# Small buffers moved in front of x, so that the operand buffers share one offset modulo 128 bytes

### What does this kernel compute?

```python
def first_block(x, ...):                      # two layers
    for l in range(DEPTH):
        h = rmsnorm(x, pre_norm_g[l])
        proj = h @ w_in[l]                    # 1024 x 10,944 columns
        (u, v, z_a, c_q, c_kv, k_rope, z_b, x_c, z_c,
         g_a, g_b, g_c) = jnp.split(proj, cuts, axis=-1)
        y_a = gmlp_spatial(u, v, ...) * jax.nn.silu(z_a)
        y_b = mla_attention(c_q, c_kv, k_rope, ...) * jax.nn.silu(z_b)
        y_c = rg_lru(x_c, ...) * jax.nn.silu(z_c)
        merged = (jax.nn.sigmoid(g_a) * (y_a @ w_proj_a[l])
                  + jax.nn.sigmoid(g_b) * (y_b @ w_proj_b[l])
                  + jax.nn.sigmoid(g_c) * (y_c @ w_proj_c[l]))
        x = x + rmsnorm(merged @ w_out[l], post_norm_g[l])
    return x

def second_block(x, p, ...):                  # two layers
    for i in range(DEPTH):
        x = x + (pool_mixer(...) if i < N_A else nsa_attention(...))
        x = x + conv_ffn(rmsnorm_2(x, norm_ffn[i]), ffn_up[i], ..., ffn_down[i])
        gate = jax.nn.sigmoid(rmsnorm_2(x, norm_ple[i]) @ ple_gate[i])
        x = x + gate * (p[i] @ ple_proj[i])
    return rmsnorm_2(x, norm_final)
```

### Which lines change?

Seven small buffers (st, cell, sink, decay, dt1, sm, ln) are allocated in front of x instead of behind diag and hf. In whole multiples of 32 bytes they take 64, 32, 32, 96, 320, 256 and 32 bytes per partition, 832 in all. The buffers x, h_hi, h_lo, m, w_hi, raw, w_lo, diag and hf, which are each a multiple of 1024 bytes long, move from 32 to 96 bytes behind a multiple of 128. The overlays begin where they began, 96 bytes behind a multiple of 128. No instruction changes but for its addresses.

```diff
         cst = sb("cst", [P, NCONST])
         par = sb("par", [P, 7 * P])
+        st = sb("st", [P, 10])
+        cell = sb("cell", [P, 1])
+        sink = sb("sink", [P, 8])
+        decay = sb("decay", [P, L, LT])
+        dt1 = sb("dt1", [P, 4, L, LT])
+        sm = sb("sm", [P, 4, 16])
+        ln = sb("ln", [P, 8])
         x = sb("x", [P, TT, D])
         h_hi = sb("h_hi", [P, KT, TOK], F32R)
         h_lo = sb("h_lo", [P, KT, TOK], F32R)
...
         raw = [landing[f"raw{b}"] for b in range(RING)]
         w_lo = [sb(f"w_lo{b}", [P, PIECE], F32R) for b in range(RING)]
         diag = sb("diag", [P, TT, P])
-        st = sb("st", [P, 10])
-        cell = sb("cell", [P, 1])
-        sink = sb("sink", [P, 8])
         hf = sb("hf", [P, 2, TOK])
-        decay = sb("decay", [P, L, LT])
-        dt1 = sb("dt1", [P, 4, L, LT])
-        sm = sb("sm", [P, 4, 16])
-        ln = sb("ln", [P, 8])
```

### What did one profiled run look like?

The page is one execution under the profiler, slowest core; times in us unless marked ns, Lnnn a source line. Parts: engine busy times, 40 slices in busy tenths (PEclk is TensorE's granted clock), DMA queues, the critical chain, the costliest instruction groups (busy, mean ns, idle before and its releaser), DMA issues.

```text
span 1499.5 us, 23159 instructions
## 1 busy us (share of the span) xinstructions
PE 1458.7 (97%) x9357; PEld 1321.4 (88%) x9357; DVE 1048.9 (70%) x1575; ACT 873.6 (58%) x1512; POOL 84.6 (6%) x138
## 2 busy tenths in 40 slices
PE   7999999999999999999999999999899999999997
PEld 7998999788789989897887899998799878999886
DVE  6736669886666446698876778874666664888745
ACT  6465756564464656575544666654583554666545
POOL 9100000006000000000000000000000000000000
PEclk9999999999999999999999999999999999999999
DMA  7624476566656244665675446666535104665553
GB/s 240 184 60 148 113 226 183 181 185 196 190 152 171 78 121 140 198 183 179 187 228 184 155 146 211 211 188 191 156 103 150 36 1 134 189 183 183 176 176 112
DMA packets 188922, 240.99 MB, mean 161 GB/s; under 512 B 19054, under 2 KB 133922, under 8 KB 188816
## 3 DMA queue, kind: packets, MB, share of 16 engines
q1 hardware_dynamic: 182944, 228.66, 50.7%
q0 software_dynamic: 5776, 10.82, 2.5%
q10 hardware_dynamic: 96, 0.03, 0.0%
HBM read 238.42 MB, written 1.05 MB: 160 GB/s over the span
## 4 chain that ended last, share of the span: by engine, by line
PE 87%; DVE 6%; ACT 3%; DMA 2%; issue 2%; POOL 0%; DVEq 0%; POOLq 0%
PE bank L607 25%; PE bank L610 25%; PE bank L611 25%; PE bank L803 2%; DVE w_lo L1770 1%; PE bank L1136 1%; PE bank L730 1%; ACT T L1711 1%; PE bank L741 1%; DMA raw<-in_mla_w_ukv 1%; PE bank L1093 1%; DMA raw<-in_w_out 1%; PE bank L1050 1%; ACT w_hi L1240 1%; PE bank L1122 1%
## 5 line engine op out<-in xcount | busy, mean ns | idle before, releaser
L1770 DVE TENSOR_TENSOR w_lo<-raw,w_hi 128x1024 fp32r<-128x1024 f32 (+2 forms) x452 | 521.8, 1172 | 250.1 <-ACT w_hi L1240 247.6
L1240 ACT CAST w_hi<-raw 128x1024 fp32r<-128x1024 f32 (+2 forms) x452 | 450.9, 1007 | 281.8 <-DMA raw<-in_w_in 117.8
L607 PE MATMUL bank<-h_hi,w_hi 128*128 128x256 f32 (+1 forms) x1640 | 465.7, 284 | 1.2 <-issue 1.2
L610 PE MATMUL bank<-h_lo,w_hi 128*128 128x256 f32 (+1 forms) x1640 | 463.9, 283 | 0.0
L611 PE MATMUL bank<-h_hi,w_lo 128*128 128x256 f32 (+1 forms) x1640 | 463.7, 283 | 0.0
L607 PEld LDWEIGHTS bank<-h_hi,w_hi 128*128 128x128 f32 (+1 forms) x1640 | 313.3, 191 | 1.7 <-issue 1.5
L610 PEld LDWEIGHTS bank<-h_lo,w_hi 128*128 128x128 f32 (+1 forms) x1640 | 313.3, 191 | 0.1
L611 PEld LDWEIGHTS bank<-h_hi,w_lo 128*128 128x128 f32 (+1 forms) x1640 | 313.3, 191 | 0.0
L607 PE MATMUL bank<-w_hi,h_hi 128*128 128x512 f32 (+1 forms) x464 | 176.8, 381 | 1.0 <-issue 1.0
L611 PE MATMUL bank<-w_hi,h_lo 128*128 128x512 f32 (+1 forms) x464 | 175.6, 378 | 0.0
L610 PE MATMUL bank<-w_lo,h_hi 128*128 128x512 f32 (+1 forms) x464 | 175.5, 378 | 0.0
(11 more groups left out here) (357 smaller groups left out, 2137.0 us busy)
## 6 DMA issues: line engine op xcount, KB each, us to landing
raw<-in_w_in SPq DMA_DIRECT2D x160, 512.0 KB, 3.8
raw<-in_ffn_up SPq DMA_DIRECT2D x88, 512.0 KB, 3.6
raw<-in_ffn_down SPq DMA_DIRECT2D x40, 512.0 KB, 4.2
raw<-in_w_proj_a SPq DMA_DIRECT2D x16, 512.0 KB, 3.6
raw<-in_w_proj_b SPq DMA_DIRECT2D x16, 512.0 KB, 3.6
raw<-in_w_proj_c SPq DMA_DIRECT2D x16, 512.0 KB, 3.7
raw<-in_w_out SPq DMA_DIRECT2D x16, 512.0 KB, 3.7
raw<-in_ple_gate SPq DMA_DIRECT2D x16, 512.0 KB, 4.0
```

What stands on the lines that cost most here:

```text
L607: first = pe.matmul(out_, lh, rh, start=start, stop=False)
L610: pe.matmul(out_, lh, rl, start=False, stop=False)
L1240: act.copy(w_hi[b][:, 0:size], raw[b][:, 0:size]).then_inc(sems["hi_done"], 1)
L1770: dve.tensor_tensor(w_lo[b][:, 0:size], raw[b][:, 0:size], w_hi[b][:, 0:size].bitcast(F32), ALU.subtract).then_inc(sems["w_split"], 1)
```

### How fast was the old version?

| | before |
|---|---|
| time, median of three runs (range) | 1509.5 us (1508.65 to 1509.81) |
| the profiled execution: time, span | 1501.28 us, 1499.5 us |
| TensorE matmul busy | 1458.7 us, 97% |
| TensorE weight load busy | 1321.4 us, 88% |
| VectorE busy | 1048.9 us, 70% |
| ScalarE busy | 873.6 us, 58% |
| mean granted clock of TensorE | 0.994 |
| HBM read | 238.42 MB |

### Did it help?

Run time stayed within half a per cent, down by 0.4%.

The changed kernel took 1501.81 us (median; 1493.57 to 1505.24), beside 1507.97 us (1500.96 to 1511.95) for the kernel before. The ratio is 0.996 with an interval of 0.9946 to 0.9974, so the gain is 0.26 to 0.54%, or 3.9 to 8.1 us. Both medians are of 20 executions; the 1509.5 us of the first three lies 1.5 us higher.

A forecast was written before the change was run, and what follows sets the result against it. The prediction took TensorE to bound the kernel: 7.5 us gained on wide matmuls less 2.4 us lost on narrow ones, net about 5 us, gave 1504 us. It stated 1503.0 us, range 1486 to 1512.

The forecast's parts named there:

- TensorE sets the time: Whole kernel: TensorE is 87% of the chain of waits, so only faster or slower streaming of matmuls reaches the end.
- VectorE takes no part: VectorE's 1024-wide operation: 1223 ns from buffers at 32 bytes, 1222 ns at 96, so the offsets do not matter to it.
- 1,248 wide matmuls times 6 ns: Products with y, yc, ya, yb, p and c as stationary operand: each matmul loses 6 ns, 7.5 us gained.
- 600 narrow (256-wide) matmuls times 4 ns: Matmuls streaming c or the second block's h from the overlays: they lose a 4 ns advantage, 2.4 us lost.
- the forecast sum: Whole kernel: 7.5 us gained and 2.4 us lost, net about 5 us gained, 1504 us.
- streamed h stays at 283 ns: The 4,848 matmuls with streamed h: duration unchanged at 283 ns.
- rival by which the streamed operand's offset alone counts: The 4,848 streamed-h matmuls would gain 4 ns each, another 19 us, down to 1486 us; no separate chance given.
- the one by which an offset of 96 costs the stationary operand by itself: 1,248 wide matmuls with h pay 6 ns, the 4,848 pay 1 to 2 ns: 1518 us; no separate chance given.
- The 1518 us: Whole kernel: time given for the strongest way to the slower side; the slower side as a whole had chance 0.20.
- the prediction's own sum of 1504: Whole kernel: time after the net gain of about 5 us; the prediction then stated 1503.0 us.
- the order of the operands: Matmul operands at unequal offsets: one order in memory takes 4 ns less, the other 6 ns more, than equal offsets.
- The modulus of 128: Buffer offsets in all matmul pairs: counted behind a multiple of 128 bytes, 32 against 96, and equal after the change.

### Why the prediction came out, and where a step missed

The main cause: a matmul's time depends on the distance in memory between its streamed and its stationary operand, and the change made that distance a multiple of 256 bytes for the 512-wide matmuls that stream weights past y, yc, ya, yb or p, activations in the overlay region, as stationary operand. They fell from 395 to 389 ns. It is the pairing that counts: with the weights and the overlays both moved by 64 bytes, at an unchanged distance, the kernel took 1506.01 us beside 1506.39 and these matmuls stayed at 395; with a single buffer of 64 bytes moved in front of x, which makes the distance 768 bytes, they took 389 and the kernel 1499.43 us beside 1508.75.

Point by point:

- That TensorE sets the time, so a few nanoseconds per matmul reach the end, held: the chain of waits is 87% TensorE before and after.
- That VectorE takes no part held: its 1024-wide subtraction took 1223 ns before and 1222 ns after.
- The gain was put at 1,248 wide matmuls times 6 ns, 7.5 us. The busy times give 7.4: 3.3 with y (three lines of 69.6 us, now 68.5), 1.3 with yc, 1.2 each with ya and yb, 0.3 with p and 0.1 with c.
- The loss was put at 600 narrow (256-wide) matmuls times 4 ns, 2.4 us: those that stream c or the second block's h, both in the overlays. It was 1.9: 1.0 with c (30.6 + 29.0 + 29.0 us, now 30.9 + 29.3 + 29.4) and 0.9 with the second block's h, which has 64 matmuls a line and not about 104 (18.4 + 17.8 + 17.8 us in the stretch around 1160 us, now 18.7 + 18.1 + 18.1). The term was too large in its count and, at 3 ns with c, in its size.
- Net 5.5 us by these rows, 3.9 to 8.1 by the times; the forecast sum was about 5. All rows of streamed h together rose by 1.9 us (459.1 + 457.2 + 457.1, now 459.8 + 457.8 + 457.7); the 1.0 beyond the second block's h fell on pairs whose distance is the same before and after, part of it around 1100 us, where the granted clock was 0.94 instead of 0.97.
- That streamed h stays at 283 ns held for the h of the front buffers, because h and the weights moved together. The rival by which the streamed operand's offset alone counts, with 19 us more, fell with it; the trace before spoke against it already, with 389 and 395 ns for weights streamed from one and the same offset. So did the one by which an offset of 96 costs the stationary operand by itself: with y and the weights both at a multiple of 128 instead of both at 96 the kernel took 1500.23 us and y still 389 ns. The 1518 us given for this one does not come out of its own terms: y would have kept its 395 ns, and 1509.5 + 7.5 + 4.8 to 9.7 is 1522 to 1527, far above the stated top of 1512.
- That 1503.0 lies so near 1501.81 is in part luck: it is 1 us below the prediction's own sum of 1504, for no stated reason, and the 1509.5 us it started from were three executions, 1.5 us above the median of twenty.

One step of the mechanism missed: the order of the operands. The prediction read the 4 ns less and the 6 ns more as two orders of one distance. Moving the weight rings alone, so that h and the weights stood apart the other way round, refuted it. By the order, streamed h should have taken 290 ns there and the kernel about 1530 us; they took 279 ns and 1492.67 us. What the sign went by is the form: at 64 bytes modulo 256 the 256-wide matmul with 128 stationary columns was about 4 ns faster than at a multiple of 256, and the 512-wide one 2 to 6 ns slower, whichever operand lay higher. The 256-wide one became faster with stationary h and streamed weights, too (283 to 279 ns). The sum was not touched by this, since the change only took pairs from unequal to equal, for which both sizes had been read from the trace.

The modulus of 128 was also taken over unexamined. With three small buffers moved so that everything began 96 bytes behind a multiple of 128, but 128 bytes apart modulo 256, y stayed at 395 ns and the kernel took 1508.76 us beside 1506.39: the gain needs 256. The change has it because its distance is zero modulo 1024.

What in the reading of operands depends on the distance was not shown. The records place the cost: with stationary y the weight load took 188 ns before and after, and only the matmul changed; with streamed c the load itself went from 188 to 191 ns. The Trainium skill, in "SBUF — State Buffer", section "A bandwidth-pool intuition that's wrong (but worth ruling out)", lists for TensorE a read port for the moving operand and a second, independent one for the weight load. By independence alone the distance between the two would not matter; 395 against 389 ns at one and the same form shows that here it does.

### What carries over to other kernels?

Where TensorE sets the time and its matmuls come back to back, compare the mean duration of one form across operands from different regions: 395 beside 389 ns for the same 128x512 shape was a sign of layout, at no cost in instructions. Look at the distance between streamed and stationary buffers, modulo 256 in this kernel, rather than at the alignment of either, and choose it by form: a multiple of 256 was better for the 512-wide form, 64 off it for the 256-wide one with 128 stationary columns. And count what each layout does to the largest group first: here 4,848 streamed-h matmuls had more to give than the 1,248 that the change made faster. With the weight rings moved alone, so that streamed h and the weights stood 64 bytes modulo 256 apart and y and the weights a multiple of 256, the kernel took 1492.67 us beside 1506.39.

### What did the runs show of the hardware that was not expected?

- A 256-wide fp32r matmul with 128 stationary columns took 283 ns (streamed h) or 282 (streamed c) with its operands a multiple of 256 bytes apart, and 279 ns at 64 modulo 256, on either side; at 128 streamed c stayed at 282. The 512-wide one (the rows of lines 610 and 611 with y or h stationary) took 389 ns at a multiple, 391 to 396 otherwise.
- The distance does not settle the time alone: at one distance, 64 modulo 256, streamed h ran at 281 ns in one stretch of the first layer and at 276 in the like stretch of the second. Why is open.
- With only 64 stationary columns the 256-wide matmul went the other way: 276 ns at a multiple of 256, 281 at 64 modulo 256.
- Distances of 0, 512 and 768 bytes modulo 1024 were alike: 389 ns for stationary y, ratios of 0.996, 0.9962 and 0.9956.
- In one stretch of the second block's attention the granted clock varies between executions of nearly the same program: 0.98 before and 0.67 after from 1200 to 1220 us, though in the 20 us ahead TensorE was busy throughout in both (20.00 us each, granted 0.85 and 0.83); why was not shown. Executions of the changed kernel with mean clocks of 0.994 to 0.996 took 1493.57 to 1496.99 us, the others 1499.43 to 1505.24. This spread is as large as the gain, which is why single spans could not decide it.
